# FFN up projections feature-major: weights stationary, 256 tokens moving, row scale as a row over the tokens

**Profile.** The page is one execution under the profiler, slowest core; times in us unless marked ns, Lnnn a source line. Parts: engine busy times, 40 slices in busy tenths (PEclk is TensorE's granted clock), DMA queues, the critical chain, the costliest instruction groups (busy, mean ns, idle before and its releaser), DMA issues.

```text
span 1609.6 us, 24365 instructions
## 1 busy us (share of the span) xinstructions
PE 1576.6 (98%) x9778; PEld 1378.2 (86%) x9778; DVE 1043.3 (65%) x1263; ACT 737.4 (46%) x905; POOL 223.0 (14%) x182
## 2 busy tenths in 40 slices
PE   7999999999999999999999999999999999999997
PEld 6888898899999978888888888988999999788886
DVE  5554579888887545554665455888888865555546
ACT  6344453535455345443564345434444533544444
POOL 1000024353330000000000000243344100000000
PEclk9999999999999999999999999999999999999999
DMA  8655644465445556555565555445544465466551
GB/s 261 192 183 183 182 132 110 130 180 147 139 131 187 204 163 193 199 182 184 171 199 183 183 184 155 132 117 147 182 131 142 145 209 189 140 210 196 185 183 66
DMA packets 245077, 270.92 MB, mean 168 GB/s; under 512 B 12560, under 2 KB 226152, under 8 KB 245012
## 3 DMA queue, kind: packets, MB, share of 16 engines
q1 hardware_dynamic: 239504, 266.90, 52.8%
q10 hardware_dynamic: 5364, 2.98, 0.6%
q0 software_dynamic: 144, 0.15, 0.0%
HBM read 268.94 MB, written 1.05 MB: 168 GB/s over the span
## 4 chain that ended last, share of the span: by engine, by line
PE 85%; DVE 7%; issue 3%; ACT 2%; POOL 1%; DMA 1%; SPq 0%; DVEq 0%; ACTq 0%; POOLq 0%
PE bank L1389 27%; PE bank L1419 16%; PE bank L1420 16%; PE bank L1421 16%; DVE w_lo L834 2%; PE bank L1588 1%; PE bank L1463 1%; ACT w_hi L517 1%; DVE xcv L1048 1%; PE bank L1793 1%; PE bank L1414 1%; PE bank L1650 1%; PE bank L1594 1%; PE bank L1405 1%; DVE zs L1099 1%
## 5 line engine op out<-in xcount | busy, mean ns | idle before, releaser
L834 DVE TENSOR_TENSOR w_lo<-w_raw,w_hi 128x2048 fp32r<-128x2048 f32 x248 | 578.1, 2334 | 296.5 <-ACT w_hi L517 296.5
L517 ACT ACTIVATE w_hi<-w_raw 128x2048 fp32r<-128x2048 f32 x248 | 473.6, 1913 | 201.3 <-PE bank L1421 114.2
L1389 PE MATMUL bank<-u_hi,w_hi 128*128 128x256 f32 x1152 | 334.8, 291 | 6.0 <-DVE w_lo L834 6.0
L1389 PE MATMUL bank<-u_lo,w_hi 128*128 128x256 f32 x1152 | 320.5, 278 | 0.0
L1389 PE MATMUL bank<-u_hi,w_lo 128*128 128x256 f32 x1152 | 320.4, 278 | 0.0
L1419 PE MATMUL bank<-w_hi,ha_hi 128*128 128x512 f32 x704 | 279.2, 397 | 2.3 <-DVE w_lo L834 1.4
L1421 PE MATMUL bank<-w_hi,ha_lo 128*128 128x512 f32 x704 | 275.1, 391 | 0.0
L1420 PE MATMUL bank<-w_lo,ha_hi 128*128 128x512 f32 x704 | 274.6, 390 | 0.0
L1389 PEld LDWEIGHTS bank<-u_hi,w_hi 128*128 128x128 f32 x1152 | 216.7, 188 | 16.3 <-issue 9.6
L1389 PEld LDWEIGHTS bank<-u_lo,w_hi 128*128 128x128 f32 x1152 | 216.8, 188 | 5.5 <-issue 5.3
L1389 PEld LDWEIGHTS bank<-u_hi,w_lo 128*128 128x128 f32 x1152 | 217.5, 189 | 0.0
(11 more groups left out here) (272 smaller groups left out, 2380.0 us busy)
## 6 DMA issues: line engine op xcount, KB each, us to landing
w_raw<-in_w_ffn_dram SPq DMA_DIRECT2D x262, 512.0 KB, 4.3
w_raw<-in_w_in_dram SPq DMA_DIRECT2D x160, 512.0 KB, 4.9
w_raw<-in_w_branch_b_dram SPq DMA_DIRECT2D x32, 512.0 KB, 4.5
w_raw<-in_w_branch_a_dram SPq DMA_DIRECT2D x16, 512.0 KB, 4.4
w_raw<-in_w_out_dram SPq DMA_DIRECT2D x16, 512.0 KB, 4.0
w_raw<-in_w_ple_gate_dram SPq DMA_DIRECT2D x16, 512.0 KB, 4.7
y_feat<-in_w_ple_dram ACTq DMA_DIRECT2D x2, 1024.0 KB, 5.0
h<-in_x_dram SPq DMA_DIRECT2D x2, 512.0 KB, 5.4
```

The lines of the kernel that those rows point to most:

```text
L517: a_.activation(whi[slot][:, :, :], raw[slot][:, :, :], ACT.Copy).then_inc(sem["w_hi"], 1)
L834: v_.tensor_tensor(wlo[slot][:, :, :], raw[slot][:, :, :], whi[slot][:, :, :].bitcast(F32), ALU.subtract).then_inc(sem["w_lo"], 1)
L1389: i = mm(o, w[slot][:, k, cs], x[:, k, :], start=(k + q == 0 and not seeded), stop=(k == KD - 1 and q == 2 and not seeded), skip_group_che ...
```

**Old kernel.**

| | before |
|---|---|
| median of 3 runs | 1610.47 us |
| profiled execution, its own time | 1611.34 us |
| its span in the trace | 1609.6 us |
| TensorE busy (matmul / weight load) | 98% / 86% |
| VectorE, ScalarE, GpSimd busy | 65%, 46%, 14% |
| chain that ended last | PE 85%, DVE 7%, issue 3%, ACT 2% |
| lines of the chain | L1389 27%; L1419, L1420, L1421 16% each |
| `w_lo` on VectorE, L834 | x248, mean 2334 ns |
| `w_hi` on ScalarE, L517 | x248, mean 1913 ns |
| mean granted TensorE clock | 0.998 |

**Computes.**

```python
def rmsnorm(x, g):
    r = lax.rsqrt(jnp.mean(xf * xf, axis=-1, keepdims=True) + EPS)
    return (xf * r).astype(x.dtype) * g

def swiglu(u, w1, w3, w2):
    return (jax.nn.silu(u @ w1) * (u @ w3)) @ w2

# D_MODEL = 1024, SEQ = 256, D_FF = 2816, DEPTH = 2
for i in range(DEPTH):
    h = h + 0.5 * swiglu(rmsnorm(h, g_ffn1[i]), w1_ffn1[i], w3_ffn1[i], w2_ffn1[i])
    ...  # mixer: projections, mLSTM, SSD, merge
    h = h + 0.5 * swiglu(rmsnorm(h, g_ffn2[i]), w1_ffn2[i], w3_ffn2[i], w2_ffn2[i])
    ...  # gated per-layer inputs
```

**Modification.** Blocks of tiles 1 to 10 of each FFN (tile 0 stays as it was) hold 128 weight columns stationary and move 256 tokens, so that the middle rows come out with features on the partitions. The row scale is needed along the tokens: once per FFN, ScalarE builds two diagonals of `rms`, TensorE multiplies them by ones into bank 3, and ScalarE copies that to `rB`. VectorE multiplies the gate by `rB`, ScalarE takes SiLU, VectorE multiplies by `rB` again and then by the value rows; ScalarE and VectorE split the result into `h1_hi` and `h1_lo`. Tiles 1 to 10 have no transposes. `ha_hi` and `ha_lo` (the FFNs' normalized rows, and a mixer operand later) begin at an offset of 512 in 1024 bytes; `u_hi` began there before, and `yb_hi` too.

```diff
+        top[0] = place(top[0], 512, 1024)
         ha_hi = sb("ha_hi", [P, 2 * MH, S], F32R)
...
# ScalarE
+                def silu_rows(n):
+                    act.wait_ge(sem["g_scaled"], n)
+                    a_.activation(sa[:, :, :], h1f[:, :, :], ACT.Silu).then_inc(sem["g_silu"], 1)
+
                 def h1_high(n, b):
-                    act.wait_ge(sem["h1T_done"], n)
-                    a_.activation(h1_hi[b][:, :, :], two(6 - 2 * b), ACT.Copy).then_inc(sem["h1_hi_ready"], 1)
+                    act.wait_ge(sem["h1f_ready"], n)
+                    a_.activation(h1_hi[b][:, :, :], h1f[:, :, :], ACT.Copy).then_inc(sem["h1_hi_ready"], 1)
...
+                for c in range(NC):
+                    i = a_.activation(rdiag[:, c, :], ident[:, :], ACT.Copy, scale=rms[:, c:c + 1])
+                i.then_inc(sem["ffn_diag"], 1)
...
                     sh(0)
-                    h1_high(F * FT + j + 1, b)
+                    if begins:
+                        act.wait_ge(sem["h1T_done"], F + 1)
+                        a_.activation(h1_hi[0][:, :, :], two(6), ACT.Copy).then_inc(sem["h1_hi_ready"], 1)
+                        act.wait_ge(sem["ffn_sum"], F + 1)
+                        a_.activation(rB[:, :], bank[3][:, 0:S], ACT.Copy).then_inc(sem["ffn_rB"], 1)
                     sh(1)
-                    silu("up0_done", F * FT + j + 2, 0, 1 - b)
-                    silu("unit_done", lay * NU + jj * 6 + (3 * b + k0 + 3 + RING + 1), 1, 1 - b)
+                    silu_rows(n)
                     if last:
-                        h1_high(F * FT + FT, 0)
-                    sh(2)
+                        h1_high(n, 1 - b)
+                        sh(2)
+                    else:
+                        sh(2)
+                        h1_high(n, 1 - b)
...
# VectorE
+                def gate_scaled(n, done_value, b):
+                    dve.wait_ge(sem["h1_ready"], done_value - 1)
+                    dve.wait_ge(sem["up0_done"], done_value)
+                    v_.tensor_tensor(h1f[:, :, :], two(6 - 2 * b), by_token(rB[:, :]), ALU.mult).then_inc(sem["g_scaled"], 1)
+                    dve.wait_ge(sem["g_silu"], n)
+                    v_.tensor_tensor(sa[:, :, :], sa[:, :, :], by_token(rB[:, :]), ALU.mult).then_inc(sem["s_scaled"], 1)
+
+                def product_rows(n, done_value, b):
+                    dve.wait_ge(sem["s_scaled"], n)
+                    dve.wait_ge(sem["unit_done"], done_value)
+                    v_.tensor_tensor(h1f[:, :, :], two(7 - 2 * b), sa[:, :, :], ALU.mult).then_inc(sem["h1f_ready"], 1)
...
                     lo(lay, jj * 6 + (k + 1), (k + 1) % RING)
-                    product(F * FT * 2 + j * 2 + 3, "up0_done", F * FT + j + 2, 0, 1 - b)
-                    product(F * FT * 2 + j * 2 + 4, "unit_done", lay * NU + jj * 6 + (3 * b + k0 + 3 + RING + 1), 1, 1 - b)
+                    if begins:
+                        dve.wait_ge(sem["ffn_rB"], F + 1)
+                    gate_scaled(n, j, 1 - b)
+                    product_rows(n, lay * NU + jj * 6 + (3 * b + k0 + 3 + RING + 1), 1 - b)
                     if last:
-                        h1_low(F * FT + FT, 0)
-                    lo(lay, jj * 6 + (k + 2), (k + 2) % RING)
+                        h1_low(j, 1 - b, h1f[:, :, :])
+                        lo(lay, jj * 6 + (k + 2), (k + 2) % RING)
+                    else:
+                        lo(lay, jj * 6 + (k + 2), (k + 2) % RING)
+                        h1_low(j, 1 - b, h1f[:, :, :])
...
# TensorE
+                def up(slot, b, rows0, start, gate_done=None):
+                    for m in range(4):
+                        o = bank[b + m // 2][:, (m % 2) * S:(m % 2 + 1) * S]
+                        cs = slice(m * P, (m + 1) * P)
+                        for k in range(4):
+                            for q, (w, x) in enumerate(((whi, x2[0]), (whi, x2[1]), (wlo, x2[0]))):
+                                i = mm(o, four(w[slot])[:, k, cs], x[:, rows0 + k, :],
+                                       start=(start and m % 2 == 0 and k + q == 0),
+                                       stop=(not start and k == 3 and q == 2), skip_group_check=True)
+                        if gate_done is not None and m == 1:
+                            i.then_inc(gate_done, 1)
+                    i.then_inc(sem["unit_done"], 1)
...
                     weights(lay, jj * 6 + (3 * b + k0 + 2))
-                    wide(s[2], nb, 0, x2, 0, True, False)
-                    wide(s[2], nb + 1, 1, x2, 0, True, False).then_inc(sem["unit_done"], 1)
-                    h1_transposed(j * 2 + (F * FT * 2 + 2), b)
+                    up(s[2], nb, 0, True)
+                    if opens:
+                        h1_transposed()     # with the two matmuls of rdiag by ones behind it
                     weights(lay, jj * 6 + (3 * b + k0 + 3))
-                    wide(s[0], nb, 0, x2, 4, False, True).then_inc(sem["up0_done"], 1)
-                    wide(s[0], nb + 1, 1, x2, 4, False, True).then_inc(sem["unit_done"], 1)
+                    up(s[0], nb, 4, False, gate_done=sem["up0_done"])
                     weights(lay, jj * 6 + (3 * b + k0 + 4))
+                    if opens:
+                        pe.wait_ge(sem["ffn_rB"], F + 1)
                     pe.wait_ge(sem["h1_ready"], F * FT + j + 1)
```

More of the change, by code:

```diff
@@ L251, in trunk @@
             wsm_loaded p_loaded out_stored rows_done m4_clear par_tr h_ready sq_ready var_ready rms_ready
-             u_hi_ready u_lo_ready silu_done prod_done h1_hi_ready h1_ready small_done x_abs sp_exp
+             u_hi_ready u_lo_ready silu_done prod_done h1_hi_ready h1_ready g_scaled g_silu s_scaled h1f_ready ffn_diag ffn_sum ffn_rB small_done x_abs sp_exp
             dA_ready ea_ready cum_done cum_exp row_tr row_ready row_back tok_ready r_built seg_done exp_done
@@ L583, in ffn, with block @@
                 silu("unit_done", lay * NU + (k0 + 1 + RING + 1), 1, 0)
-                def block(jj, b, last=False):
-                    j = jj * 2 + b
+                for c in range(NC):
+                    i = a_.activation(rdiag[:, c, :], ident[:, :], ACT.Copy, scale=rms[:, c:c + 1])
+                i.then_inc(sem["ffn_diag"], 1)
+                def block(jj, b, begins=False, last=False):
+                    n = jj * 2 + (F * (FT - 1) + b + 1)
                     def sh(r):
@@ L592, in block @@
                     sh(0)
-                    h1_high(F * FT + j + 1, b)
+                    if begins:
[3 more added lines that the diff above has]
+                        a_.activation(rB[:, :], bank[3][:, 0:S], ACT.Copy).then_inc(sem["ffn_rB"], 1)
                     sh(1)
-                    silu("up0_done", F * FT + j + 2, 0, 1 - b)
-                    silu("unit_done", lay * NU + jj * 6 + (3 * b + k0 + 3 + RING + 1), 1, 1 - b)
+                    silu_rows(n)
                     if last:
-                        h1_high(F * FT + FT, 0)
-                    sh(2)
-                with nc.scalar.Fori(0, (FT - 3) // 2) as jj:
+                        h1_high(n, 1 - b)
[3 more added lines that the diff above has]
+                        h1_high(n, 1 - b)
+                block(0, 0, begins=True)
+                block(0, 1)
+                with nc.scalar.Fori(1, (FT - 3) // 2) as jj:
                     block(jj, 0)
@@ L913, in product, with h1_low @@
                                             in1=sa[:, c, :], op0=ALU.mult, op1=ALU.mult).then_inc(sem["prod_done"], 1)
-                def h1_low(n, b):
+                def gate_scaled(n, done_value, b):
[8 more added lines that the diff above has]
+                    v_.tensor_tensor(h1f[:, :, :], two(7 - 2 * b), sa[:, :, :], ALU.mult).then_inc(sem["h1f_ready"], 1)
+                def h1_low(n, b, src):
                     dve.wait_ge(sem["h1_hi_ready"], n)
-                    v_.tensor_tensor(h1_lo[b][:, :, :], two(6 - 2 * b), h1_hi[b][:, :, :].bitcast(F32),
+                    v_.tensor_tensor(h1_lo[b][:, :, :], src, h1_hi[b][:, :, :].bitcast(F32),
                                      ALU.subtract).then_inc(sem["h1_ready"], 1)
@@ L922, in ffn, with block @@
                 dve.wait_ge(sem["rms_ready"], lay * 4 + 2 * f + 1)
-                product(F * FT * 2 + 1, "up0_done", F * FT + 1, 0, 0)
+                product(F * 2 + 1, "up0_done", F * FT + 1, 0, 0)
                 slo(lay, k0 + 3)
-                product(F * FT * 2 + 2, "unit_done", lay * NU + (k0 + 1 + RING + 1), 1, 0)
-                def block(jj, b, last=False):
-                    j = jj * 2 + b
+                product(F * 2 + 2, "unit_done", lay * NU + (k0 + 1 + RING + 1), 1, 0)
+                def block(jj, b, begins=False, last=False):
+                    n = jj * 2 + (F * (FT - 1) + b + 1)
+                    j = jj * 2 + (F * FT + b + 2)
                     k = k0 + 4 + 3 * b
                     lo(lay, jj * 6 + k, k % RING)
-                    h1_low(F * FT + j + 1, b)
+                    if begins:
```

(28 more changed lines are left out.)

**Forecast.** The prediction took TensorE to bound the changed blocks and summed 1610.5 - 18 (transposes) + 1 (small row-scale matmuls) = about 1593 us, with the halving free; range 1587 to 1611 us.

**Outcome.** Change in run time: -0.24%.

The changed kernel takes 1607.36 us (median of 8 runs, 1605.77 to 1609.08) against 1611.43 us for the kernel before in the same session (median of 8, 1610.39 to 1613.03). The ratio is 0.9976, 95% interval 0.9966 to 0.9986: faster by 0.24%, 4 us, where the prediction had 17 us.

A forecast was written before the change was run, and what follows sets the result against it.

The forecast's parts named there:

- Bound and waits: In the changed blocks: TensorE, busy in 98% of the span, is the bound; h1 rows are wanted late, so no new wait.
- Transposes: In 40 FFN blocks: removing four transposes and the restart behind them saves 0.45 us per block, 18 us on TensorE.
- Two of those cost 226.6 ns, so the halving itself is free: In each block's up matmuls: 96 of 256 columns at 113.3 ns cost the same as 48 of 512.
- The way to the other side: Up matmuls at the merge stage's 117.7 ns lose 17 us, plus 0.2 us wait per block: about 1618 us; slower 0.11.
- The placement of `ha`: Rows `ha` begin at offset 512 like the projection rows, but so does merge-stage `yb`: pace not settled, no size given.
- The two small matmuls: Row-scale matmuls added once per FFN: an estimated 0.3 us each time, 1 us together.

**Why the prediction was right in its direction and wrong in its size.**

A block here is one of the ten per FFN that do up matmuls; the first of each FFN still has the transposes of tile 0, and the other 36 are the later blocks.

- **Bound and waits: right.** It held that TensorE bounds the blocks and that the longer chain on VectorE and ScalarE brings no new wait. After the change TensorE had 0.0 us of idle time ahead of the up matmuls.
- **Transposes: right.** It took 0.45 us for the four transposes of a block with the restart behind them, 18 us for 40. With four transposes put back in the 36 later blocks a block grew from 16.75 to 17.00 us; that is 0.45 us less the 48 x 4.5 ns = 0.2 us that the matmuls behind them gained.
- **"Two of those cost 226.6 ns, so the halving itself is free": the step that failed.** It carried the 113.3 ns per 256-column matmul, read from one row of the mixer's projection units, over to the FFN. In the 36 later blocks a step takes 117.8 ns: 11.31 us for 96 matmuls, where 48 matmuls of 512 columns took 48 x 226.6 ns = 10.88 us. Over 36 blocks that gives back 36 x 96 x 4.5 ns = 15.6 us of the 18. This is the main cause of the small gain, and it is not a property of the tiles alone: with one 128-column transpose ahead of each of these stretches, a useless instruction, the step went to 113.4 ns in 35 of the 36 and the kernel to 1598.34 us, 9 us below the change as it was.
- **The way to the other side: its pace was right, its wait was not.** It named the 117.7 ns of the merge stage and put 17 us on it, with 0.2 us of waiting per block on top. The pace came, the wait did not. It was treated as the less likely case, because the projection units were taken to run at 113.3. They run at both paces: before the change 2,088 of their 3,456 matmuls are in stretches at 113.3 and 1,368 in stretches at 117.8, all with the same `u` tiles moving. The row that was read came from a fast stretch, and the others in the same timeline were not looked at.
- **The placement of `ha`: left open, and needed.** The prediction said that it does not settle the pace. It does not, but without it the step is 119.9 ns and the kernel takes 1618.76 us, slower than before the change by 0.56%.
- **The two small matmuls: too cheap.** It took 0.3 us for them in each FFN. They add 0.37 us (32.17 to 32.54 in the timeline of the changed kernel), and the transposes ahead of them take 0.44 us to the next matmul instead of 0.35: about 0.45 us each time, 1.8 us in the four FFNs.
- **The end of an FFN: not in the sum.** Before the change TensorE did the transposes of the last tile between its last down matmuls, and six matmuls later it paused where it waits for `h1_ready`: one step of 193.22 - 192.71 = 0.51 us in place of 0.23.

```profile
188.40 0.39 PE L1419 MATMUL bank<-w_hi,h_hi 128*128 128x512 f32 x1
...
192.71 0.39 PE L1421 MATMUL bank<-w_hi,h_lo 128*128 128x512 f32 x1
193.22 0.47 PE L1419 MATMUL bank<-w_hi,h_hi 128*128 128x512 f32 x1
...
197.42 1.04 PE L1414 MATMUL bank<-ident,h 128*128 128x128 f32 x8
```

These down matmuls took 197.42 - 188.40 = 9.02 us, and the same 36 take 8.16 us after the change (188.81 to 196.97). Of the 0.86 us the transposes are 0.45; the other 0.4 us, 1.6 us in four FFNs, went with the pause.

So the terms are -18, +15.6, +1.8 and -1.6, together -2.2 us, where the two traces' spans differ by -2.6 us and the medians by -4.1. Stretch by stretch the traces say the same: the later blocks -1.4 us, the opening blocks +2.1, the ends of the FFNs -3.4. That the change came out faster is in part luck: without the pause, which the prediction did not have, the terms come to -0.6 us. The `ha` matmuls of the merge stage gained 0.8 us (384 of them, from 120.0 to 117.8 ns with the new offset), but each of the two mixers as a whole took the same to within 0.2 us; some of their projection stretches changed pace, in either direction.

The Trainium skill, page "TensorE: Matmul & The Clock Gate", section "Back-to-back issue gap", gives 262 cycles as the gap of an isolated matmul of 256 columns at 2.4 GHz, from which an estimate is 109 ns. The shorter step of 113.3 ns here, at a mean granted clock of 0.996 (the 2.4 GHz level), is 4% above that and the longer one of 117.8 ns 8%. The same page of the Trainium skill, section "Step-by-step: what each phase is for", says that loading the next weights takes no read bandwidth from the running matmul. The step of 113.3 ns, with a weight load under every matmul, roughly agrees with that. At the slower paces load and matmul are longer together: one load of three takes 192 ns instead of 188 where the step is 117.8, and all three where it is 119.9. Which of the two holds up the other the runs do not show.

What in the entry sets the pace stays open: the runs show that a break changes it, not why, and the kind of matmul ahead does not settle it. Three of the four first up units in the opening blocks went at 113.3 ns straight out of 512-column matmuls, and all eight projection stretches behind a single small transpose of `kT` went at 117.8 before the change.

**What to carry to other kernels.**

A step measured in one stretch is a price for that stretch's operands and for its entry: before halving the columns of a matmul, read the step of the narrow form in every stretch that the trace has, with the same moving tile and behind the same kind of predecessor. Where a long row of narrow float32r matmuls follows wide ones, look at its first ten steps; if they settle a few per cent too high, try one short matmul of another form ahead of the row, and the offset of the moving tile, and read the step again, as a short matmul ahead went with either pace here. Removing a small item from the bound engine also takes away what it did as a break, so check the pace of what stood behind it.

**What the runs showed of the hardware that was not expected.**

The same 256-column float32r matmuls, on the same tiles, have two lasting paces, 113.3 and 117.8 ns, chosen at the entry of a stretch and kept over up to 96 matmuls of the up units. With the moving tile's start moved by 192 bytes (offset 320 for 512, the weight tiles at 320) there is one pace, 120 ns, for either entry. The weight loads of these matmuls show which pace it is: none, one or all of three successive loads take 192 ns instead of 188.
